# Weight tiles of five stages streamed through TensorE in another order of 32-, 64- or 128-byte pieces

**Profile.** How to read it: one execution, slowest core, us unless ns; L and a number is a source line. 1 busy time by engine, 2 the same in 40 slices (tenths; PEclk the granted TensorE clock), 3 DMA queues, 4 the chain that set the end, 5 groups by cost and what they waited for, 6 DMA issues and landing times.

```text
span 1064.3 us, 18004 instructions
## 1 busy us (share of the span) xinstructions
PE 1039.5 (98%) x7768; PEld 963.3 (91%) x7768; DVE 479.2 (45%) x788; ACT 555.9 (52%) x768; POOL 779.6 (73%) x201
## 2 busy tenths in 40 slices
PE   8889999999999998999999999999999999999997
PEld 7767899998889997899998899999999988999986
DVE  5872353349834776515322142821284343633303
ACT  7692544444358786454444356466565456444520
POOL 5713799879678742889888769687676768988890
PEclk9989999999999998999999999999999999999999
DMA  9403655555445332675555356454442655555541
GB/s 363 145 2 120 240 195 199 198 192 190 177 193 198 121 120 80 215 247 195 196 198 198 122 198 233 165 195 150 159 167 80 213 186 216 185 186 191 194 155 40
DMA packets 27456, 186.61 MB, mean 175 GB/s; under 512 B 3169, under 2 KB 3425, under 8 KB 5873
## 3 DMA queue, kind: packets, MB, share of 16 engines
q1 hardware_dynamic: 25184, 178.83, 47.0%
q10 hardware_dynamic: 2192, 6.62, 1.8%
HBM read 184.39 MB, written 1.05 MB: 174 GB/s over the span
## 4 chain that ended last, share of the span: by engine, by line
PE 92%; DVE 4%; ACT 2%; DMA 1%; issue 0%; DVEq 0%; SPq 0%; ACTq 0%
PE ps L407 28%; PE ps L409 28%; PE ps L408 28%; PE ps L1485 1%; ACT arena L863 1%; PE ps L1157 1%; DMA stage<-in_tiles 1%; DVE arena L2358 1%; DVE arena L1071 1%; DVE arena L1083 1%; DVE arena L1066 1%; PE ps L2193 0%; PE ps L2194 0%; ACT arena L871 0%; PE ps L683 0%
## 5 line engine op out<-in xcount | busy, mean ns | idle before, releaser
L391 POOL TENSOR_TENSOR wl<-stage,wh 128x2048 fp32r<-128x2048 f32 x166 | 767.2, 4641 | 248.2 <-ACT wh L387 224.4
L387 ACT ACTIVATE wh<-stage 128x2048 fp32r<-128x2048 f32 (+1 forms) x167 | 318.1, 1907 | 110.6 <-DMA stage<-in_tiles 109.8
L407 PE MATMUL ps<-xh,wh 128*128 128x256 f32 x1328 | 370.5, 279 | 0.8 <-DVE wl L532 0.8
L408 PE MATMUL ps<-xl,wh 128*128 128x256 f32 x1328 | 368.4, 277 | 0.0
L409 PE MATMUL ps<-xh,wl 128*128 128x256 f32 x1328 | 368.4, 277 | 0.0
L407 PEld LDWEIGHTS ps<-xh,wh 128*128 128x128 f32 x1328 | 250.0, 188 | 2.1 <-DVE wl L532 1.1
L408 PEld LDWEIGHTS ps<-xl,wh 128*128 128x128 f32 x1328 | 250.1, 188 | 0.3
L409 PEld LDWEIGHTS ps<-xh,wl 128*128 128x128 f32 x1328 | 249.3, 188 | 0.0
L407 PE MATMUL ps<-wh,xh 128*128 128x512 f32 (+2 forms) x400 | 134.5, 336 | 1.1 <-DVE xl L1116 0.9
L409 PE MATMUL ps<-wh,xl 128*128 128x512 f32 (+2 forms) x400 | 132.5, 331 | 0.0
L408 PE MATMUL ps<-wl,xh 128*128 128x512 f32 (+2 forms) x400 | 132.3, 331 | 0.0
(11 more groups left out here) (378 smaller groups left out, 1160.0 us busy)
## 6 DMA issues: line engine op xcount, KB each, us to landing
stage<-in_tiles SPq DMA_DIRECT2D x167, 1024.0 KB, 4.9
arena<-in_ln_g ACTq DMA_DIRECT2D x4, 512.0 KB, 3.6
arena<-in_ln_b ACTq DMA_DIRECT2D x4, 512.0 KB, 5.1
arena<-in_x_t SPq DMA_DIRECT2D x1, 1024.0 KB, 5.4
x_res<-in_x SPq DMA_DIRECT2D x1, 1024.0 KB, 20.4
out<-x_res SPq DMA_DIRECT2D x4, 256.0 KB, 2.0
stage<-in_tiles SPq DMA_DIRECT2D x1, 544.0 KB, 9.1
arena<-in_pre_mix_norm ACTq DMA_DIRECT2D x1, 512.0 KB, 6.8
```

Source lines behind the costliest of these rows:

```text
L387: nc.scalar.activation(tile_of(wh, n, *part), tile_of(stage, n, *part), ACT.Copy).then_inc(hi_done, 1)
L391: nc.gpsimd.tensor_tensor(tile_of(wl, n), tile_of(stage, n), tile_of(wh, n).bitcast(F32), ALU.subtract).then_inc(lo_done, 1)
L407: mm(out_, lh, rh, start=start, stop=False, skip_group_check=skip)
L408: mm(out_, lh, rl, start=False, stop=False, skip_group_check=skip)
```

**Old kernel.**

| | before |
|---|---|
| time, median of 3 runs | 1068.94 us (1066.43 to 1069.19) |
| profiled execution: span of its instructions | 1064.3 us |
| TensorE matmul busy | 1039.5 us, 98% |
| TensorE weight loads busy | 963.3 us, 91% |
| GpSimd busy | 779.6 us, 73% |
| ScalarE busy | 555.9 us, 52% |
| VectorE busy | 479.2 us, 45% |
| share of TensorE in the chain that ended last | 92% |
| mean granted clock of TensorE | 0.992 of full speed |

**Task.**

```python
def swiglu(x, w_gate, w_up, w_down):
    return (jax.nn.silu(x @ w_gate) * (x @ w_up)) @ w_down

def hgrn2_mixer(x, lb, w_in, g_norm, w_o):
    h = x @ w_in
    q, f, i, g = jnp.split(h, [HGRN_F_DIM, 2 * HGRN_F_DIM, 2 * HGRN_F_DIM + D_MODEL], axis=-1)
...
    return o.reshape(B, T, D_MODEL).astype(dt) @ w_o
```

**Modification.** In five stages the host permutes the 1024 columns of the weight, each half of 512 by itself, and TensorE undoes it by an access pattern. `in` reads every second piece of `e` columns first and then the others; `far` reads by turns a piece of the first 256 columns and one of the last 256; `out` reads the moving tile straight through and writes the sums to PSUM in every second piece, then the others. Pieces are 8, 16 or 32 float32 values: 32, 64 or 128 bytes. The number of instructions, their operands and the sums in PSUM are as before.

```diff
+READ = {"ffn0_down": ("in", 2, 16), "hi": ("in", 2, 8), "hwo": ("out", 2, 16), "ffn1_down": ("far", 2, 16),
+        "ffn2_down": ("in", 2, 32)}
+
+def as_read(name):
+    if name not in READ:
+        return np.arange(2 * 512)
+    kind, b, e = READ[name]
+    i = np.arange(512)
+    if kind == "far":
+        of = i.reshape(b, 512 // b // e, e).transpose(1, 0, 2).reshape(-1)
+        to = np.empty(512, int)
+        to[of] = i
+    else:
+        to = i.reshape(512 // b // e, b, e).transpose(1, 0, 2).reshape(-1)
+        if kind == "in":
+            of, to = to, np.empty(512, int)
+            to[of] = i
+    return np.concatenate([to, 512 + to])
...
     def row_blocks(name, w):
...
-            tiles.append(rows(w, 2 * j, 2 * j + 2))
+            tiles.append(rows(w[:, as_read(name)], 2 * j, 2 * j + 2))
...
+        def streamed(n, y, o):
+            x = tile_of(y, n, o, o + 512)
+            kind, b, e = reading(n)
+            if kind == "in":
+                return x.rearrange("p (l b e) -> p b l e", b=b, e=e)
+            if kind == "far":
+                return x.rearrange("p (b l e) -> p l b e", b=b, e=e)
+            return x
+
+        def landed(n, x):
+            kind, b, e = reading(n)
+            return x.rearrange("p (l b e) -> p b l e", b=b, e=e) if kind == "out" else x
+
+        def reading(n):
+            for name, (of, b, e) in READ.items():
+                if FIRST[name] <= n < FIRST[name] + (NF // 2 if "down" in name else 4):
+                    return of, b, e
+            return None, 1, 1
...
         def rows_t(pe, n, t, bank, k_hi, k_lo, start, stop, src=None, halves=(0, 1)):
...
-                    last = mm3(ps[:, bank + c, :], (high[:, k_hi + k, x], low[:, k_lo + k, x]),
-                               (tile_of(wh, n, o, o + 512), tile_of(wl, n, o, o + 512)), start and k == 0, stop and k == 1, skip=True)
+                    last = mm3(landed(n, ps[:, bank + c, :]), (high[:, k_hi + k, x], low[:, k_lo + k, x]),
+                               (streamed(n, wh, o), streamed(n, wl, o)), start and k == 0, stop and k == 1, skip=True)
```

**Predicted.** The prediction took TensorE's own streaming to bound all five stages; the change touches 984 matmuls, adds no instruction, byte or wait and leaves their rate the same, so the sum is 0 and the time 1069 us, range 1063 to 1081.

**Effect.** The edit cost 0.89% of the run time.

| | before | after |
|---|---|---|
| time, median | 1067.95 us (4 runs, 1066.43 to 1069.19) | 1076.37 us (4 runs, 1076.02 to 1078.32) |
| ratio, with its 95% interval | | 1.0089 [1.0077, 1.0101] |
| profiled execution: span of its instructions | 1064.3 us | 1074.3 us (its own time 1076.07 us) |
| TensorE matmul busy | 1039.5 us | 1048.5 us |
| TensorE weight loads busy | 963.3 us | 963.3 us |

The kernel is slower by 0.89% by the ratio; the two medians differ by 8.4 us and the spans of the two profiled executions by 10.0 us. The distance between starts in the five stages accounts for the growth of the span. The timelines of TensorE after (start, duration, line) have two rows of one line in each stage; the rows left out between them are matmuls too, three to each repeat of the line.

The account below looks back on a forecast made before the run.

Parts of the forecast that it names:

- TensorE's own streaming: In all five stages it was said to bound the kernel, one 512-column matmul every 226.7 ns, with other engines and loads not setting the pace.
- both stretches: First FFN's down product and a stretch near the end with the other engines idle: both 226.7 ns a matmul, clock 1.00.
- the upper end of the range: In the changed stages, a fixed cost for every piece, by the author's estimate; the range ended at 1081 us.
- The step that failed: In the five stages, pieces are runs of 8 columns or more, so the stream keeps its rate: sum 0, 1069 us.
- the 13.4 ns: Per 512-column matmul, time beyond 213.3 ns at 2.4 GHz, read as about one cycle per 16 columns; the change acts only there.
- The 1063 us at the lower end: Fast end of the range for the whole kernel, by the author's estimate; faster was given a chance of 0.16.
- a rule for PSUM: Rival for `hwo`: piecewise writes at half the rate make its 96 matmuls cost 21.8 us more, 1090.7 us; chance 5%.

**Why the prediction was right in its range and wrong in its likeliest reason.**

**What bounds the kernel.** The prediction said that TensorE's own streaming sets the pace in the five stages, and that the change could only act on the distance between starts of its 984 matmuls. That held. TensorE's time outside matmuls grew by 1.0 us only (24.8 to 25.8 us), the granted clock is 1.00 in both stretches, and the sum of the longer distances (10.2 us) agrees with the growth of the span (10.0 us). Before, all five stages started a 512-column matmul every 226.7 ns; after, it was 240 ns with every second piece of 16 columns, 240 with pieces of 16 from two ends by turns, 236.7 with every second piece of 32, 232.5 with every second piece of 8, and 226.7 where only the sums were written in pieces. The measured 1076.37 us lies inside the stated range of 1063 to 1081 us, but partly by luck: the upper end of the range was the author's estimate of a fixed cost for every piece, and the runs refute such a cost (below).

**The step that failed.** It was the sentence that every piece is a run of 8 columns or more, and that the stream would therefore go on at the same rate, which gave a sum of 0 and 1069 us. None of the rows that were read ahead of it showed a moving operand read in pieces, so that step had nothing under it. The trace of the kernel before does hold 24 such matmuls: in the third block 512 columns are read in four pieces of 128, the starts of the pieces 256 columns apart, beside another stationary operand.
```profile
782.08 0.39 PE L407 MATMUL ps<-wh,lat_h 128*128 128x512 f32 x1
...
783.47 0.39 PE L407 MATMUL ps<-wh,lat_h 128*128 128x512 f32 x1
```
Six start in 1.39 us, one every 231.7 ns and not every 226.7. They run in two groups of 12, too short to settle the price, but they were a sign that a read in pieces may cost something.

The main cause of the slower kernel is the order in which the moving tile is read. With the weights permuted as well, but the tile read straight through and the sums written in the pieces, in all five stages, the kernel took 1066.81 us, ratio 0.9993 to before, against 1076.37 us. With the reading orders put into other stages the distances went with the order and not with the stage: every second piece of 16 columns took 240 ns in `hi` and in the last FFN too. The length of a piece alone is not what counts. Where each matmul moved 24 pieces of 16 columns (384 in all) at a fixed step, pieces 80 columns apart took 173.3 ns, as a read without gaps did, and the same pieces 64 columns apart took 183.3 ns.

A read that takes the quarters in turn cost nothing, whether it stays in the row, skips every second row (pieces of 64 columns: 226.7 ns) or jumps a row at every piece of 16 (80 columns apart: 173.3 ns for 384 columns). A read that stays in one quarter (64 columns apart) cost most, 183.3 ns for 384 columns, and reads of two quarters (every second piece of 16 or 32 columns: 240 and 236.7 ns for 512; pieces of 16 that lie 32 columns apart: 180 ns for 384) lie between. The number of quarters alone doesn't decide: the read from two ends by turns goes through all four, but twice to each before the next, and at 240 ns it costs as much as every second piece of 16.

This sorting was formed after two runs with other orders and written down ahead of the run with fixed steps, which bore out the steps of 80, 32 and 64 columns; each step ran once, in one stage. Why the quarter should count was not shown, and rows of 256 and of 512 bytes weren't told apart. The sorting leaves open the 5.8 ns of every second piece of 8 columns, and the step of 48 columns, which takes all four quarters backwards: it cost 3.4 ns, and 6.7 ns (180.0 against 173.3) after TensorE had paused once in the middle of the stage, with the order unchanged. So the 10.0 ns between 80 and 64 columns apart carry the argument, and the 3.3 ns between 64 and 32 don't.

**The upper end of the range.** The 1081 us were the author's estimate that each piece costs one and the same time. No run shows that term. The direction was right, the term wrong: 64 pieces that were read out of order cost 5.8 ns a matmul (0.09 ns each), 32 cost 13.3 ns (0.42 ns each), 16 cost 10.0 ns (0.62 ns each), and 8 (pieces of 64 columns, in a later run) cost nothing. The losses add up to 10.2 us, where the upper end leaves 12 us above the predicted 1069 us.

**The gain that was thought possible.** The prediction saw room for the change only in the 13.4 ns that 512 columns take beyond 213.3 ns, and read them as one cycle for every 16 columns. The 1063 us at the lower end were the author's estimate; none of the orders that were tried went below 226.7 ns. What the runs have beside the 2.4 GHz and the 213.3 ns are two lengths in the run with fixed steps. There 27 matmuls of 384 columns without a gap took 4.68 us, and 24 matmuls of 512 columns read straight through, a few microseconds later, took 5.44 us:
```profile
431.15 0.39 PE L430 MATMUL ps<-wl,xh 128*128 128x512 f32 x1
...
436.59 0.39 PE L430 MATMUL ps<-wl,xh 128*128 128x512 f32 x1
```
That is 173.3 and 226.7 ns: 53.3 ns for 128 columns, 0.417 ns each or 2.4 columns per ns. At this rate 512 columns are 213.3 ns and 384 are 160.0 ns, which leaves 13.3 to 13.4 ns at either length; one cycle (0.417 ns) for every 16 columns would leave 10.0 ns at 384, that is 170.0 ns and not 173.3. The rate is itself taken from these two lengths of one run, so the equal rest says no more than they do. What the 13.4 ns are stays open.

**The writes.** A rival for the HGRN2 output product (`hwo`), the one stage whose sums the change writes in pieces, was a rule for PSUM by which such writes run at half the rate, for 21.8 us more. No run shows that rule or that half. The stage kept 226.7 ns, and with the sums of all five stages written in pieces of 32, 64 and 128 bytes each kept 226.7 ns.

**A rival that fell as the main cause.** If the loss came from collisions between the moving reads and the next weight load's reads, the author's estimate was that it would go down with the size of the weight load. With 32 instead of 128 stationary columns the pieces of 16 still took 240 ns; only 3.3 and 1.7 ns went at pieces of 8 and 32. With the tiles stored 64 bytes further on, the three down products kept their pace. The place and the weight load aren't without effect, though: in that run the two HGRN2 stages (`hi` and `hwo`) lost another 3.2 and 2.5 ns, and with 32 stationary columns a read straight through lost 5.0 ns. Why was not found.

**What to carry to other kernels.**

On a kernel that TensorE bounds, the order of the moving operand is part of its price: a pattern with 64-byte pieces cost 6% of a 512-column float32r matmul here (240 against 226.7 ns), or, with another distance between the pieces (80 columns), nothing. Where a layout must be undone in the product, do it on the side of the sums, where pieces of 8, 16 and 32 columns cost nothing here (226.7 ns in all five stages), or read in pieces of 64 columns, which cost nothing in the one stage that was tried (226.7 ns). A pattern that no row of the profile has shown has no price yet; measure it in one stage before it counts as free.

**What the runs showed of the hardware that had not been expected.**

- Every second piece of 16 columns gives distances that alternate, 236 and 244 ns, though the three matmuls of a product repeat in threes; the read from two ends gives 240 each time, and so do the same pieces of 16 in tiles stored 64 bytes further on. After, in the first FFN's down product:
```profile
260.21 0.41 PE L430 MATMUL ps<-wl,hh 128*128 128x512 f32 x1
260.46 0.40 PE L431 MATMUL ps<-wh,hl 128*128 128x512 f32 x1
260.69 0.41 PE L429 MATMUL ps<-wh,hh 128*128 128x512 f32 x1
```
- A smaller weight load can slow the stream: with 32 stationary columns three stages whose moving tile is read straight through (`wo`, `hwo`, `out`) went from 226.7 to 231.7 ns.
- One and the same pattern can run at two paces: pieces 48 columns apart started every 176.7 ns until TensorE paused once, and every 180.0 ns behind the pause.
- The distance between starts isn't proportional to the columns: 384 columns without a gap took 173.3 ns, where three quarters of the 226.7 ns for 512 are 170.0 ns.
